# Opening of a three-part transformer block: zero matmuls first, norm vectors beside the first x tile, and a new order of the first preparations

**Profile.** The page is one execution under the profiler, slowest core; times in us unless marked ns, Lnnn a source line. Parts: engine busy times, 40 slices in busy tenths (PEclk is TensorE's granted clock), DMA queues, the critical chain, the costliest instruction groups (busy, mean ns, idle before and its releaser), DMA issues.

```text
span 855.2 us, 12381 instructions; the slowest of 8 cores (851.4 to 855.2 us)
## 1 busy us (share of the span) xinstructions
PE 833.3 (97%) x4924; PEld 787.7 (92%) x4924; DVE 667.3 (78%) x974; ACT 398.0 (47%) x498; POOL 27.9 (3%) x24
## 2 busy tenths in 40 slices
PE   4999999999999999999999999999999999899996
PEld 4999999999999999999999989988997788888886
DVE  3989977756677677775776966977989987989986
ACT  5634333413323324431442344464224579688875
POOL 0000000000000000000000431100000000000000
PEclk9999999999999999999999999999999999999999
DMA  8220422411322322141124125558223396999993
GB/s 255 90 100 1 99 65 85 143 53 51 99 57 92 99 67 82 53 146 50 50 76 171 54 94 180 181 196 262 99 105 130 122 305 228 287 341 344 341 325 130
DMA packets 21256, 122.06 MB, mean 143 GB/s; under 512 B 2496, under 2 KB 2768, under 8 KB 9424
## 3 DMA queue, kind: packets, MB, share of 16 engines
q1 hardware_dynamic: 20448, 119.29, 42.3%
q10 hardware_dynamic: 576, 1.44, 0.6%
q0 software_dynamic: 176, 0.55, 0.4%
HBM read 120.74 MB, written 0.52 MB: 142 GB/s over the span
## 4 chain that ended last, share of the span: by engine, by line
PE 93%; DVE 3%; ACT 2%; DMA 1%; issue 1%; DVEq 0%; ACTq 0%; POOLq 0%
PE ps L563 11%; PE ps L565 11%; PE ps L564 11%; PE ps L652 9%; PE ps L651 9%; PE ps L648 9%; PE ps L595 8%; PE ps L597 8%; PE ps L593 8%; DVE w_lo L1414 2%; PE ps L617 1%; DMA vec<-vecs 1%; PE ps L841 1%; PE ps L866 1%; PE ps L622 1%
## 5 line engine op out<-in xcount | busy, mean ns | idle before, releaser
L1094 ACT ACTIVATE w_hi<-raw 128x1024 fp32r<-128x1024 f32 (+2 forms) x112 | 101.2, 909 | 159.8 <-PE ps L648 65.9
L1405 DVE TENSOR_TENSOR w_lo<-raw,w_hi 128x1024 fp32r<-128x1024 f32 (+2 forms) x112 | 115.5, 1039 | 45.2 <-ACT w_hi L1094 44.2
L1108 ACT ACTIVATE w_hi<-raw 128x1024 fp32r<-128x1024 f32 x92 | 96.4, 1057 | 83.8 <-PE ps L563 78.1
L1414 DVE TENSOR_TENSOR w_lo<-raw,w_hi 128x1024 fp32r<-128x1024 f32 x92 | 112.2, 1236 | 24.8 <-ACT w_hi L1108 23.6
L595 PE MATMUL ps<-f_lo,w_hi 128*128 128x352 f32 x352 | 112.4, 322 | 0.0
L593 PE MATMUL ps<-f_hi,w_hi 128*128 128x352 f32 x352 | 112.1, 320 | 0.0
L652 PE MATMUL ps<-h_hi,w_lo 128*128 128x352 f32 x288 | 92.8, 322 | 0.0
L651 PE MATMUL ps<-h_lo,w_hi 128*128 128x352 f32 x288 | 92.8, 322 | 0.0
L648 PE MATMUL ps<-h_hi,w_hi 128*128 128x352 f32 x288 | 92.7, 322 | 0.0
L597 PE MATMUL ps<-f_hi,w_lo 128*128 128x352 f32 x352 | 84.9, 322 | 0.0
L563 PE MATMUL ps<-h_hi,w_hi 128*128 128x288 f32 (+2 forms) x224 | 72.3, 323 | 0.0
(11 more groups left out here) (216 smaller groups left out, 1751.4 us busy)
## 6 DMA issues: line engine op xcount, KB each, us to landing
raw<-w_slabs SPq DMA_DIRECT2D x61, 1024.0 KB, 5.6
raw<-w_slabs SPq DMA_DIRECT2D x18, 768.0 KB, 6.8
late_raw<-w_slabs SPq DMA_DIRECT2D x10, 1024.0 KB, 15.3
key_raw<-w_slabs SPq DMA_DIRECT2D x9, 1024.0 KB, 24.2
last_raw<-w_slabs SPq DMA_DIRECT2D x9, 1024.0 KB, 23.3
raw<-w_slabs SPq DMA_DIRECT2D x22, 256.0 KB, 5.4
later_raw<-w_slabs SPq DMA_DIRECT2D x3, 1024.0 KB, 23.4
x_t<-x_in ACTq DMA_DIRECT2D x4, 352.0 KB, 10.9
```

Of the source, the lines that this page charges most:

```text
L1094: a.activation(ringed(w_hi, first, n, wide), staged(d, at, n, wide), ACT.Copy).then_inc(granule_rounded, n)
L1405: v.tensor_tensor(ringed(w_lo, first, n, wide), staged(d, at, n, wide), ringed(w_hi, first, n, wide).bitcast(F32), ALU.subtract).then_inc( ...
L1414: v.tensor_tensor(ring_slab(w_lo, s), raw_slab(s), ring_slab(w_hi, s).bitcast(F32), ALU.subtract).then_inc(slab_split, 1)
```

**Timings so far.**

| what | value |
|---|---|
| median of 3 executions | 857.04 us (856.82 to 857.34) |
| profiled execution: its time / span of its slowest core | 856.96 / 855.2 us |
| spans of the 8 cores | 851.4 to 855.2 us |
| granted TensorE clock, each core | 0.998 or 0.999 |
| PE busy / VectorE / ScalarE | 833.3 (97%) / 667.3 (78%) / 398.0 us (47%) |
| chain that ended last | PE 93%, DVE 3%, ACT 2%, DMA 1%, issue 1% |
| load of the first x tile issued (ScalarE's queue) | 0.74 us |
| load of the norm vectors issued (GpSimd's queue) | 1.25 us |
| one square of an x tile on ScalarE | 0.77 us |

**Task.**

```python
x = x + 0.5 * swiglu_ffn(rmsnorm(x, ffn1_norm), ffn1_w_gate, ffn1_w_up, ffn1_w_down)
h = rmsnorm(x, mix_norm); proj = h @ w_in          # u_conv, q, k, v, g_conv, g_attn
x = x + (sigmoid(g_conv) * y_conv + sigmoid(g_attn) * y_attn) @ w_o
x = x + 0.5 * swiglu_ffn(rmsnorm(x, ffn2_norm), ffn2_w_gate, ffn2_w_up, ffn2_w_down)
out = rmsnorm(x, final_norm)

def rmsnorm(x, g):      return x * rsqrt(mean(x * x, -1) + EPS) * g
def swiglu_ffn(h, g, u, d): return (silu(h @ g) * (h @ u)) @ d
```

**Modification.** It touches only the opening. VectorE writes zeros to half of a buffer, and TensorE multiplies zeros six times in float32 into the banks of the mean before it waits for data. The norm vectors (48 columns) stand ahead of the first x tile in one input and come in one load on ScalarE's queue, in place of a load of their own on GpSimd's; the convolution's taps have a buffer of their own. Of the four first weight granules, the last two go to ScalarE's queue, between the x tiles there. The squares of the opening get eight places of their own and are taken in pairs behind pieces 2 and 3, the last four behind piece 7. The mean's matmuls stand inside the second tile, behind its first piece; the second tile's up product moves to the banks of the mean. In the fourth tile two VectorE steps move behind the product of the hidden tile. The buffers' other places are left out below.

```diff
@@ -164,21 +164,29 @@
 X_BEFORE = (0, 4, 6, 7)
 V_NORM1, V_MIX, V_NORM2, V_LNG, V_LNB, V_DWB = range(0, 48, 8)
-V_TAPS = 48
-N_VEC = V_TAPS + KT * TAPS
+N_VEC = 48
+N_WARM = 6
 C_IDENT, C_MEAN = 0, P
 N_CONST = 2 * P
 N_SLOPES = SLOTS * GROUPS
-BANK_USES, B_TILE, B_DOWN = [], [], []
+BANK_USES, B_TILE, B_UP, B_DOWN = [], [], [], []
 for _c, _n in enumerate(CHUNKS):
     for _i in range(FIRST_TILE[_c], FIRST_TILE[_c] + _n):
         B_TILE.append(len(BANK_USES))
         if _i < PLAIN:
-            BANK_USES += [("gate", _i)] * 2 + [("up", _i)] * 2
+            BANK_USES += [("gate", _i)] * 2
+            if _i == 1:
+                BANK_USES += BANK_USES[-8:-4]
+            B_UP.append(len(BANK_USES))
+            BANK_USES += [("up", _i)] * 2
             if _i == 0:
                 BANK_USES += [("mean", 0)] * 2
+            elif _i == 1:
+                BANK_USES += BANK_USES[-8:-6]
         else:
             BANK_USES += [(_what, _i - PLAIN) for _what in ("P6", "P1", "P7", "P5", "P4")]
     if len(BANK_USES) % 2:
...
@@ -233,6 +241,9 @@
             h_lo = alloc("h_lo", [P, KT, TOKENS], F32R, model)
             t_hi = alloc("t_hi", [P, 3, 4, PART], F32R, model)
             t_lo = alloc("t_lo", [P, 3, 4, PART], F32R, model)
+        with ExitStack() as opening:
+            alloc("h_first", [P, 2 * KT * TOKENS], F32, opening)
+            squares1 = alloc("squares1", [P, KT, TOKENS], F32, opening)
         with ExitStack() as attention:
             p_t = alloc("p_t", [P, KEYS], F32, attention)
             gates = alloc("gates", [P, 2, D_MODEL], F32, attention)
@@ -261,7 +272,10 @@
         with ExitStack() as ffn1:
-            x_t = alloc("x_t", [P, KT, TOKENS], F32, ffn1)
+            x_and_norms = alloc("x_and_norms", [P, N_VEC + KT * TOKENS], F32, ffn1)
+            vec = x_and_norms[:, 0:N_VEC]
+            x_t = x_and_norms[:, N_VEC:].rearrange("p (k t) -> p k t", k=KT)
+            first_load = x_and_norms[:, 0:N_VEC + TOKENS]
             f_hi = alloc("f_hi", [P, max(CHUNKS), TOKENS], F32R, ffn1)
             f_lo = alloc("f_lo", [P, max(CHUNKS), TOKENS], F32R, ffn1)
             squares2 = alloc("squares2", [P, 2, TOKENS], F32, ffn1)
...
@@ -459,8 +475,9 @@
         def _(sp):
             for i in range(4):
-                sp.dma_start(flat(staged(0, 3 + i, 1)), w_slabs[0][:, i * GRANULE:(i + 1) * GRANULE]).then_inc(
-                    first_landed[i] if i < 3 else load_landed[0], 16)
+                if i < 2:
+                    sp.dma_start(flat(staged(0, 3 + i, 1)), w_slabs[0][:, i * GRANULE:(i + 1) * GRANULE]).then_inc(
+                        first_landed[i], 16)
                 d = 2 * i + 1
                 sp.dma_start(x_t[:, d], x_in[d]).then_inc(x_loaded[d], 16)
             for d in range(1, N_LOADS):
...
@@ -521,9 +538,6 @@
         @block.gpsimd
         def _(pool):
             p = nc.gpsimd
-            pool.dma_start(vec[:, 0:V_TAPS], vecs[:, 0:V_TAPS]).then_inc(vec_loaded, 16)
             for i in range(KT):
                 pool.wait_ge(squared, KT + i + 1)
@@ -607,6 +621,9 @@
+            pe.wait_ge(zeros_made, 1)
+            for _ in range(N_WARM):
+                pe.matmul(pair(B_TILE[0] + 4)[:, 0], gbuf[:, 0:P], gbuf[:, first_part], start=True, stop=True)
             for k in range(KT):
                 g = k // 2
                 pe.wait_ge(granule_split, g + 1)
@@ -623,13 +640,13 @@
                                         h_lo[:, k, cols(h, PART)], start=False, stop=k == KT - 1)
                     if k == KT - 1:
                         end.then_inc(done, 1)
-            statistics(0, lambda h: pair(B_TILE[0] + 4)[:, h]).then_inc(mean_ready, 1)
             def plain_tile(i):
                 for w, done in enumerate((gate_ready, up_ready)):
-                    b = B_TILE[i] + 2 * w
+                    b = B_UP[i] if w else B_TILE[i]
                     wait_bank(b)
                     for k in range(KT):
+                        if i == 1 and w == 0 and k == 1:
+                            statistics(0, lambda h: pair(B_TILE[0] + 4)[:, h]).then_inc(mean_ready, 1)
                         g = G_TILE[i] + 2 * w + k // 4
                         pe.wait_ge(granule_split, g + 1)
                         first, end = both_parts(b, g, k % 4, (h_hi[:, k], h_lo[:, k]), k == 0, k == KT - 1)
@@ -1066,12 +1083,16 @@
         @block.scalar
         def _(act):
             a = nc.scalar
-            act.dma_start(x_t[:, 0], x_in[0]).then_inc(x_loaded[0], 16)
+            act.dma_start(first_load, first_in).then_inc(x_loaded[0], 16)
             act.wait_ge(eps_made, 1)
             a.activation(row_rstd[:, 0:1], eps[:, :], ACT.Copy).then_inc(table_loaded, 1)
             for d in range(2, KT, 2):
                 act.dma_start(x_t[:, d], x_in[d]).then_inc(x_loaded[d], 16)
+                if d < KT - 2:
+                    i = d // 2 + 1
+                    act.dma_start(flat(staged(0, 3 + i, 1)), w_slabs[0][:, i * GRANULE:(i + 1) * GRANULE]).then_inc(
+                        first_landed[i] if i < 3 else load_landed[0], 16)
             done, ops_done = [0], [0]
@@ -1113,18 +1134,26 @@
                 split_until(s + N_W)
             def square(n, i):
-                if i >= 2:
-                    act.wait_ge(square_added if n else first_added, i - 1)
-                a.activation(squares2[:, i % 2], x_t[:, i], ACT.Square).then_inc(squared, 1)
+                if n and i >= 2:
+                    act.wait_ge(square_added, i - 1)
+                a.activation(squares2[:, i % 2] if n else squares1[:, i], x_t[:, i], ACT.Square).then_inc(squared, 1)
             split_to(1)
-            act.wait_ge(vec_loaded, 16)
             for d in range(KT):
+                if d in (2, 6):
+                    split_to(2 if d == 2 else 4)
                 act.wait_ge(x_loaded[d], 16)
                 a.activation(h_hi[:, d], x_t[:, d], ACT.Copy,
                              scale=vec[:, V_NORM1 + d:V_NORM1 + d + 1]).then_inc(prep_rounded, 1)
-                split_to(min(d + 2, 4))
+                if d == 2:
+                    square(0, 0)
+                    square(0, 1)
+                elif d == 3:
+                    split_to(3)
+                    square(0, 2)
+                    square(0, 3)
+            for d in range(4, KT):
                 square(0, d)
             split_to(RING)
             act.wait_ge(mean_ready, 1)
@@ -1395,6 +1424,7 @@
         def _(dve):
             v = nc.vector
             v.memset(eps[:, :], EPS).then_inc(eps_made, 1)
+            v.memset(gbuf[:, first_part], 0.0).then_inc(zeros_made, 1)
             done, ops_done = [0], [0]
             def split_to(g):
@@ -1428,20 +1458,30 @@
                 v.scalar_tensor_tensor(h_lo[:, d], x_t[:, d], g, h_hi[:, d].bitcast(F32), ALU.mult,
                                        ALU.subtract).then_inc(prep_ready, 1)
+            def add_square(d):
+                dve.wait_ge(squared, d + 1)
+                if d == 1:
+                    v.tensor_tensor(acc[:, :], squares1[:, 0], squares1[:, 1], ALU.add).then_inc(first_added, 2)
+                else:
+                    dve.wait_ge(first_added, d)
+                    v.tensor_tensor(acc[:, :], acc[:, :], squares1[:, d], ALU.add).then_inc(first_added, 1)
             split_to(1)
             for d in range(KT):
+                if d in (2, 6):
+                    split_to(2 if d == 2 else 4)
                 dve.wait_ge(x_loaded[d], 16)
-                if d == 0:
-                    dve.wait_ge(vec_loaded, 16)
                 prep(0, d, V_NORM1)
-                split_to(min(d + 2, 4))
-                if d == 1:
-                    dve.wait_ge(squared, 2)
-                    v.tensor_tensor(acc[:, :], squares2[:, 0], squares2[:, 1], ALU.add).then_inc(first_added, 2)
-                elif d:
-                    dve.wait_ge(squared, d + 1)
-                    dve.wait_ge(first_added, d)
-                    v.tensor_tensor(acc[:, :], acc[:, :], squares2[:, d % 2], ALU.add).then_inc(first_added, 1)
+                if d == 2:
+                    add_square(1)
+                elif d == 3:
+                    split_to(3)
+                    add_square(2)
+                    add_square(3)
+            for d in (4, 5, 6):
+                add_square(d)
+            split_to(6)
+            add_square(7)
             split_to(RING)
             dve.wait_ge(rooted, 1)
             v.reciprocal(rstd[:, :], rstd[:, :]).then_inc(rstd_ready, 1)
@@ -1470,8 +1510,6 @@
             for i in range(PLAIN):
                 split_to(G_TILE[i] + RING)
                 dve.wait_ge(gate_ready, i + 1)
-                if i == 0:
-                    dve.wait_ge(first_added, KT)
                 v.tensor_tensor(parts(gbuf), pair(B_TILE[i]), parts(rstd[:, :]), ALU.mult).then_inc(gate_scaled, 1)
                 if i == 1:
                     normalise(spare(1), 0, 4, second_part)
@@ -1483,12 +1521,10 @@
                 if i == 2:
```

(30 more changed lines are left out.)

**Predicted.** The prediction took TensorE in the opening to be bound by its supply. Second-tile start 31.36 - 26.8 - 1.3 for the mean gave 3.2 us gained; less a little, 854.1 us, range 852.3 to 856.2.

**After the run.** Run time went down by 0.71%.

The kernel after takes 851.1 us (median of its two comparable runs), the kernel before 856.96 us; ratio 0.9929, 95% interval 0.9912 to 0.9945: faster, by some 6 us, about twice what was forecast.

A forecast was written before the change was run, and what follows sets the result against it.

The forecast's parts named there:

- behind it PE is continuous and sets the pace, ... so nearly all should arrive at the end: After the opening: TensorE runs continuously, loads follow buffer releases, so nearly all of the 3.2 us gain reaches the end.
- The sum of the opening, 3.2 us: Opening, start of the second hidden tile: 31.36 before, less 26.8 forecast, less 1.3 for the mean, gives 3.2 us gained.
- The early start: Opening: norms arrive with the first x tile, so TensorE starts near 9.3 us instead of 12.22, 2.9 us gained.
- The waits for pieces: Opening: TensorE waits 0.6 us for x piece 1, 0.7 for weight piece 1, 0.7 behind ScalarE's squares; 2 us returned.
- ScalarE's work: Opening after 12.85 us: ScalarE's preparations, roundings and squares end its part for the second tile only near 26.8 us.
- The mean: Second hidden tile: the mean's matmuls, formerly ahead of that tile, now lie inside it and cost 1.3 us.
- The zeros: Wait before the first data: six float32 matmuls bring the half-speed stretch forward, up to 2.7 us more, not all surviving.
- The way to slower, TensorE falling back to half speed while it waits: Opening: waits for pieces cause two further half-speed stretches, 5.4 us, ending at about 859 us; chance of slower 0.07.

**Why the prediction was wrong.**

The main cause of the 6 us is two parts of about equal size, and the forecast saw one. The opening brings 3.2 us (mean of six cores at 36 us). Some 0.6 us of it are lost by 108 us. TensorE's matmuls then follow each other sooner, which brings another 3.1 us between 108 and 686 us, because moving the norm vectors moved h_hi, h_lo, t_hi and t_lo by 192 bytes: all of it is gained in matmuls that read these four. With that move alone, core 0 gained 1.60 us from 108 to 505 us, as with the whole change, and 1.34 from 584 to 686 us, where the whole change gained 1.37; between these two stretches its clock had fallen. With the whole change but every buffer in its old place, four cores at the full clock gained nothing from 108 to 686 us. The 0.6 us can't be put down to the move: with it alone as much was lost from 36 to 108 us, and without it 0.7 (cores 0 to 3).

- *The step that failed* is "behind it PE is continuous and sets the pace, ... so nearly all should arrive at the end". PE is continuous, but its pace was taken as fixed: the moved buffers were put at nothing, and no reason was given. From 115 to 460 us products of 352 columns on h and t step by 159.04 ns after and by 159.95 before, 0.6% on some 1,500 matmuls (1.3 us); from 455 to 686 us the matmuls that read h gain 1.85 us more on core 0. The diff told of the move: a buffer in front of h lost 48 columns.
- *The sum of the opening, 3.2 us*, equals the mean of six cores, 3.2, and that is partly luck: the cores lie between 0.9 and 4.5, and on core 2, whose rows the sum was made from, the opening brought 4.1. There its terms erred one way. The early start was put at 2.9 us and was 3.3 (12.22 to 8.95). The waits for pieces were put at 2 us and were about 1.8 (8.95 to 26.31, less 24 groups of four matmuls at 0.65), but not where forecast: none for the second x tile, which was there at 9.7 us, not near 11, and none for the second weight granule, there at 11.15, not 12.85; about 1.1 behind the squares on ScalarE, put at 0.7, and 0.6 for the second tile's weights. What held the second tile was put at ScalarE's work, to end near 26.8; that ended by 24.8 (22.83 and 1.99 long), and VectorE's split of the weights, from 24.94 for 1.22 us, came last. The mean was put at 1.3 us inside the second tile and cost 0.91, since its duration of 1.35 overlaps its neighbours. The tile began at 26.31.
- *The zeros were said to bring up to 2.7 us, most of it given back in waits.* With the zeros left out, cores 0 to 3 began with 9 to 18 matmuls at the half-speed step of 0.293 us, and led at 36 us by 2.90 us against 3.11: given back indeed, within a spread of several us from core to core.
- *The way to slower, TensorE falling back to half speed while it waits*, did not come in cores 0 to 5 of the profiled execution. It came in a kernel that had the norms in a load of their own: on two cores the data came 2.8 and 2.9 us behind the zeros and the half-speed step was back, and these cores led by 0.0 and 1.0 us. On core 1 of the change itself a wait of 2.9 us brought no fall; what decides is open.
- *The slowest core sets the time, and it changed.* Core 2 was the slowest before (855.2 us). It alone had the slower of two steps in the first four hidden tiles (a mean of 162.2 ns against 158.9 on the other five) and kept it in their down products. There the kernel after steps by 160.0 and then by 162 on every core, and so does the move alone: from 36 to 108 us the others lost 0.5 to 0.9 us, core 2 gained 0.6.

Not settled: the time of either half by itself, because every chip that ran the experiments granted less than the full clock to the kernel before as well; and why a place sets the step, since the moves also slowed products whose operands stayed: the first down products from 158.9 to 162 ns with the buffers 192 bytes lower, the later ones from 158.9 to 162.2 with them 64 bytes lower.

The Trainium skill (SBUF — State Buffer, "Operand start alignment") asks that an fp32 operand start at a multiple of 4 bytes, and says of this rule that it is "about legality, not speed". All places tried obey it, and the runs add the speed. The Trainium skill (TensorE: Matmul & The Clock Gate, "Wait — 56ns, not 53.3ns?") gives a step of N / 2.4 GHz + 2.5 ns; for 352 columns that is 149.2 ns, an estimate, with no term for an address. The traces show mean steps of 158.9 to 162.2 ns in these streams of weight loads and matmuls at the full clock.

**What to carry to other kernels.**

Where TensorE is busy nearly all the time, compare the start of the same matmul in both traces along the whole span: a lead that grows without a wait is a change of pace, and no view of waits shows it. A diff that resizes a buffer moves all that lies behind it; say where the matmul operands start, and try the large ones in several places with a measurement of every stage, since here 192 bytes lower gained 3.1 us in some stages while 64 bytes lower lost 1.5 us on balance, through a stage whose operands had not moved. An early start is worth its own length only as far as the next pieces arrive.

**What the runs showed of the hardware that was not expected.**

- The step of a matmul stream depends on where buffers lie. From 115 to 460 us, products on h and t stepped by 159.04 to 159.08 ns where these buffers start at a multiple of 128 bytes and by 159.94 to 159.95 where they start 64 bytes off, in six kernels at a granted clock of 1.00 (core 0). The remainder is no rule for other products: in the same stretch those on f, 64 bytes off throughout, stepped by 158.9 ns in five of the six kernels and by 162.2 in one.
- The same stream of matmuls keeps one of several steady steps over tens of us: in the first four hidden tiles of the kernel before, 158.9 ns on core 0 and 162.2 on core 2, same instructions and places. What picks the step is open.
- The view of the granted clock prints 1.00 where the trace has no record of it. On core 2 of the kernel before the record begins at 18.07 us, just where the step falls from 0.293 us, the 1.2 GHz level, to 0.16, and the view gives 1.00 for 12 to 18 us as well; there the level is read from the steps. Where the step went back to 0.293 us later, on core 1 with the norms in a load of their own, the view gives 0.50 (9.7 to 16.4 us).
